# A two-block transformer kernel: products inside a chunked recurrence cut from 64-row to 32-row blocks

## The edit

The first product of levels 1 to 4 (`level_f`), and the second of level 1 (`level_x`), took 64-row operands: 2 matmuls for each of 16 tiles, of 64x64 weights. E and, at level 1, XT are block diagonal in 32-row blocks there. Now each is 4 matmuls of 32x32 weights, on the diagonal blocks alone. The number of columns that each matmul moves stays 32. Per stage 32 matmuls become 64; 5 stages in each of 4 rounds are changed.

```diff
                 e = E[(lv - 1) % 2]
                 for n in range(16):
-                    for w in range(2):
-                        o = slice(64 * w, 64 * w + 64)
-                        mm = nc.tensor.matmul(ps[o, 4, n * B:n * B + B], e[o, n, :], XC[o, n, :], start=True, stop=True)
+                    for b in range(4):
+                        o, c = slice(B * b, B * b + B), slice(b % 2 * B, b % 2 * B + B)
+                        mm = nc.tensor.matmul(ps[o, 4, n * B:n * B + B], e[o, n, c], XC[o, n, :], start=True, stop=True)
                 mm.then_inc(sp_.sem, sp_.one(f"f{lv}", m))
 
             def level_x(lv):
@@ -2017,8 +2017,9 @@
                 keep_running(nc, cx, pe, 5, 2)
                 pe.wait_ge(sd.sem, sd.value(f"fm{lv}", m))
                 for n in range(16):
-                    for o in ((slice(0, 64), slice(64, P)) if lv == 1 else [slice(B * b, B * b + B) for b in range(4)]):
-                        mm = nc.tensor.matmul(ps[o, 5, n * B:n * B + B], XT[o, n, :] if lv == 1 else XTC[o, n, :], FM[o, n, :],
+                    for b in range(4):
+                        o, c = slice(B * b, B * b + B), slice(b % 2 * B, b % 2 * B + B)
+                        mm = nc.tensor.matmul(ps[o, 5, n * B:n * B + B], XT[o, n, c] if lv == 1 else XTC[o, n, :], FM[o, n, :],
                                               start=True, stop=True)
                 mm.then_inc(sp_.sem, sp_.one(f"x{lv}", m))
```

## The program it belongs to

```python
def step(S, inp):
    r_t, w_t, k_t, v_t, kk_t, a_t = inp
    sa = jnp.einsum('dbhvk,dbhk->dbhv', S, kk_t)
    S = (S * w_t[..., None, :] - sa[..., :, None] * (kk_t * a_t)[..., None, :]
         + v_t[..., :, None] * k_t[..., None, :])
    return S, jnp.einsum('dbhvk,dbhk->dbhv', S, r_t)
...
_, ys = lax.scan(step, S0, seqs)
```

## Where the time went without the edit

| | |
|---|---|
| time, median of 3 runs | 3056.62 us (3056.37 to 3067.56) |
| time of the profiled execution | 3054.51 us |
| its span | 3052.7 us |
| TensorE (PE) busy | 2941.7 us, 96% of the span |
| VectorE (DVE) busy | 1759.1 us, 58% |
| ScalarE (ACT) busy | 1292.2 us, 42% |
| mean granted TensorE clock | 0.989 of full speed |
| the recurrence's four rounds | about 255 to 500 us of the span |

### One profiled run, no edit

The page is one execution under the profiler, slowest core; times in us unless marked ns, Lnnn a source line. Parts: engine busy times, 40 slices in busy tenths (PEclk is TensorE's granted clock), DMA queues, the critical chain, the costliest instruction groups (busy, mean ns, idle before and its releaser), DMA issues. The chain is left out here.

```text
span 3052.7 us, 48356 instructions
## 1 busy us (share of the span) xinstructions
PE 2941.7 (96%) x20504; PEld 2339.6 (77%) x20504; DVE 1759.1 (58%) x2424; ACT 1292.2 (42%) x1986; POOL 131.3 (4%) x222
## 2 busy tenths in 40 slices
PE   8998997999999999999999999999999999999999
PEld 6756776788888777788888876678888866788887
DVE  5355775487874675578784477553333577543333
ACT  4234433443334436543343536644142446553241
POOL 0400000000000000010000101000000101000000
PEclk9998998999999999999999999999999999999999
DMA  5210000466532222255642320033232310122222
GB/s 165 97 59 2 4 3 3 145 184 215 177 114 94 83 97 87 80 176 193 200 142 95 105 86 1 1 109 99 97 97 94 95 59 1 49 90 97 97 97 83
DMA packets 224023, 287.89 MB, mean 94 GB/s; under 512 B 8015, under 2 KB 163959, under 8 KB 217664
## 3 DMA queue, kind: packets, MB, share of 16 engines
q1 hardware_dynamic: 213488, 226.19, 23.5%
q0 software_dynamic: 8448, 54.34, 5.2%
q10 hardware_dynamic: 1872, 4.26, 0.4%
HBM read 280.57 MB, written 2.10 MB: 93 GB/s over the span
## 5 line engine op out<-in xcount | busy, mean ns | idle before, releaser
L232 DVE TENSOR_TENSOR weights_low_all<-weights,weights_high_all 128x2048 fp32r<-128x2048 f32 x195 | 446.3, 2289 | 450.9 <-ACT weights_high_all L226 443.1
L226 ACT CAST weights_high_all<-weights 128x2048 fp32r<-128x2048 f32 x195 | 371.3, 1904 | 527.0 <-PE ps L240 522.9
L238 PE MATMUL ps<-ffn_h_high,weights_high_all 128*128 128x512 f32 x704 | 274.5, 390 | 2.2 <-PEq L494 2.2
L240 PE MATMUL ps<-ffn_h_high,weights_low_all 128*128 128x512 f32 x704 | 273.9, 389 | 0.0
L239 PE MATMUL ps<-ffn_h_low,weights_high_all 128*128 128x512 f32 x704 | 273.9, 389 | 0.0
L238 PE MATMUL ps<-mlp_h_high,weights_high_all 128*128 128x512 f32 x512 | 200.3, 391 | 2.5 <-DVE mlp_h_low L828 2.1
L240 PE MATMUL ps<-mlp_h_high,weights_low_all 128*128 128x512 f32 x512 | 199.3, 389 | 0.0
L239 PE MATMUL ps<-mlp_h_low,weights_high_all 128*128 128x512 f32 x512 | 199.3, 389 | 0.0
L238 PE MATMUL ps<-weights_high_all,mlp_hid_high 128*128 128x512 f32 x512 | 199.2, 389 | 0.0
L239 PE MATMUL ps<-weights_low_all,mlp_hid_high 128*128 128x512 f32 x512 | 199.2, 389 | 0.0
L240 PE MATMUL ps<-weights_high_all,mlp_hid_low 128*128 128x512 f32 x512 | 199.2, 389 | 0.0
(11 more groups left out here) (562 smaller groups left out, 6111.9 us busy)
## 6 DMA issues: line engine op xcount, KB each, us to landing
mod_w<-in_w_mod POOLq DMA_DIRECT2D x48, 1024.0 KB, 5.2
weights<-in_ffn_w_up SPq DMA_DIRECT2D x88, 512.0 KB, 5.1
weights<-in_w_mlp_in SPq DMA_DIRECT2D x32, 1024.0 KB, 5.4
weights<-in_w_mlp_out SPq DMA_DIRECT2D x32, 1024.0 KB, 5.0
weights<-in_ffn_w_down SPq DMA_DIRECT2D x24, 768.0 KB, 4.4
weights<-in_mix_w_in SPq DMA_DIRECT2D x13, 1024.0 KB, 5.1
weights<-in_na_w_qkv SPq DMA_DIRECT2D x12, 1024.0 KB, 5.1
weights<-in_w_in SPq DMA_DIRECT2D x12, 1024.0 KB, 5.3
```

What stands on the lines that cost most here:

```text
L226: nc.scalar.copy(st.high[s][:], st.raw[s][:]).then_inc(st.high_done, 1)
L232: nc.vector.tensor_tensor(st.low[s][:], st.raw[s][:], st.high[s][:], ALU.subtract).then_inc(st.split_done, 1)
L238: nc.tensor.matmul(out, lh, rh, start=start, stop=False)
L240: return nc.tensor.matmul(out, ll, rh, start=False, stop=stop)
```

## On the chip

New time over old: 1.0072, so slower.

The changed kernel takes 3082.17 us (median of 4 runs, 3081.65 to 3084.91) against 3056.49 us for the kernel before in the same comparison: 1.0072 times as long, 95% interval 1.0055 to 1.0088. That is 25.7 us slower; the span of the profiled execution grew from 3052.7 to 3079.9 us, 27.2 us. The recurrence alone, from its first Gram product to its last readout, grew from 267.9 to 291.4 us, 23.5 us. Another 1.8 us arose ahead of it (at 190 us a row of eight 512-column matmuls ran partly at half clock in this execution, 5.38 us in place of 3.68) and 1.9 us behind it; no line that the change touches runs in either.

The account below looks back on a forecast made before the run. The prediction took the recurrence as bound by a chain of dependent steps with TensorE mostly last to arrive. Savings of 9 and about 2 us, less 2 us for waits on issue, gave 9 us: 3047.5 us, range 3041 to 3058.

Parts of the forecast that it names:

- The price of a stage: Each changed stage in 32-row blocks takes 1.31 us instead of 2.06, saving 0.75 us; 20 stages give 15 us at most.
- What lies on the path: Level 1's two products and level 2's first save 9 us in four rounds; later levels add about 2 us.
- 2 us for waits on issue: Taken off the 11 us saving for TensorE's waits on issue, as 640 more matmuls must be fetched.
- The way to the other side: Lower clock from idle gaps and emptier matmuls, about 8 us more each round: near 3073 us; chance 0.07 (over 0.5% slower).

## Looking back

### Why the prediction was wrong

**The main cause.** The prediction forecast 9 us less; the kernel took 25.7 us more. The change doubles the instructions of 20 short stages, and TensorE then waits for its instructions. They come in packets of 16 KB, 256 at a time. A group entered after such a wait came a median 3.6 us after the one before it, while TensorE had used that one up in a median 2.0 us (1.6 to 3.2). The waits at the borders of 256 records, counted from the start of one matmul to that of the next, grew from 11.6 to 40.2 us in the recurrence, 28.6 us, against 12.9 us that the changed stages saved. A kernel with the same number of matmuls over the old 64 rows (64x32 weights) had 42.4 us of these waits and the same ratio, 1.0075 (1.0058 to 1.0091) against 1.0072; one with the old number of matmuls over 32 rows had 10.8 us. So the waits go with the instructions and not with the rows. And they go with how densely the instructions stand: the kernel before with as many thin matmuls added, which stretched each of these stages to 3.2 us, had 13.6 us of them.

**The price of a stage: right.** The prediction took 1.31 us for a stage in 32-row blocks in place of 2.06, and 15 us at most for all 20. Stages without a wait inside took 1.29 us, and the 20 took 26.7 us in place of 39.6, the waits left out.

**What lies on the path: not settled.** It reckoned that level 1 and the first product of level 2 would save 9 us, and that later levels would lose most of theirs in waits for VectorE and ScalarE. TensorE's other waits did not grow (32.5 us before, 32.1 after), but the waits for instructions gave those engines time, so the runs do not show who would have come last without them. With level 1 alone changed the kernel was 1.0016 times as long (1.0004 to 1.0028) where 6 us were to be saved: the stages gave 4.0 us and the waits for instructions took 8.4.

**The term that was mis-sized: 2 us for waits on issue.** This is the step that failed. The prediction took off 2 us because 640 more matmuls must be fetched, and gave no row for that size. It measured 28.6 us from start to start (22.3 us in the profile's view of the waits). The term was taken as a small price for each of 640 more matmuls; in fact it is a rate, paid where many instructions fall into a short time. The 2560 more records are ten more groups, and they fell into the densest part of each round. The profile before had the sign of it: 8.6 us of waits on issue in the recurrence, several of them within the 32-row stages whose price the prediction borrowed.

**The way to the other side: the right side, and the smaller cause.** As its strongest rival the prediction named a lower clock, for emptier matmuls and longer gaps: about 8 us more of each of four rounds, and a time near 3073 us. That much more did run at 1.2 GHz, 60 us of the recurrence against 28, and TensorE work that the change does not touch took 192.4 us in place of 184.1, 8.3 us more. But it is the smaller part: 28.6 us of waits and 8.3 us of slower work stand against 12.9 us saved, 24.0 us in all for 23.5 us measured in the recurrence. With 32 of 64 rows used at the old number of matmuls, where TensorE waited no more than before, the kernel was 1.0042 times as long (1.0026 to 1.0059), about 13 us, with 64 us at the lower clock. With all 64 rows used at the new number, 52 us still ran at it. A filler of 20 long matmuls in the changed kernel, about 1 us each, brought the lower clock back to 45 us and the waits to 28.3 us, and the time rose by only some 4 us: a good part of it took the place of waits. What stays open is how much of the changed kernel's lower clock comes from the rows and how much from the waits; no run separates that.

### What to carry to other kernels

Before splitting a stage into more and smaller matmuls, count its instructions against the time they run in: here 256 records of TensorE (an f32 matmul is four) came at about 3.6 us a group where TensorE waited for them, and a stretch that used them faster waited for the difference. Waits on issue that open a multiple of 256 records apart were this supply here, and a change that added instructions there paid for them although the stages themselves became shorter. A saving per stage that is read from a lone stage of the wanted shape holds only while the stages around it leave time for the instructions to come.

### What the runs showed of the hardware

The length of a short stage followed the columns of its weights, not the rows: 2.06 us for 64x64, 2.05 us for 32x64, and at twice the number of matmuls 1.29 us for both 64x32 and 32x32. The Trainium skill says of weight loads, in TensorE: Matmul & The Clock Gate, under LDWEIGHTS, that their time goes by columns and not by the contraction rows; on the rows this case's stages agree. By columns a stage gained more than in proportion: half the columns took a matmul record from 32 ns (2.06 us over 64) to 10 ns (1.29 us over 128).

Instructions came in packets of 256, each landing only after TensorE had entered the group before (a median 2.15 us after, where a wait followed), and in the dense stretches their supply set the pace: 28.6 us of added waits. The Trainium skill's page Runtime: NRT & Kernel Launch, under Instruction fetch mechanics, has the same 16 KiB blocks of 256 instructions, and calls the cost of crossing a border "mostly hidden". Here it was not: those added waits outweigh all that the change saved.

TensorE's clock fell without more idling: with 32 of 64 rows used, at 92% busy, the recurrence was granted 0.89 of full speed, where the kernel before had 0.95 at 91% busy. It fell with full rows as well: 0.91 with 64x32 weights, at 82% busy.
